# Loading the last two expert matrices of a round in sixteen transfers of eight partitions

### What is the reference?

```python
def expert_block(args):
    xb, e = args
    return (jax.nn.silu(xb @ w_gate[e]) * (xb @ w_up[e])) @ w_down[e]
```

### What was edited?

The last turn of the load loop is taken out of the loop and written out. In it the last two loads, up and down of expert 63, are each issued as 16 transfers of 8 partitions, 128 KB each, on a semaphore of their own. When all 16 have landed, the sync engine raises the ring's semaphore by 16 in their place. TensorE's code is unchanged.

```diff
+        last_in = [sem("last_up_in"), sem("last_down_in")]
...
+            def load_in_rows(n, expert, signal):
+
+                for at in range(0, P, 8):
+                    rows = slice(at, at + 8)
+                    sp.dma_start(ring[rows, n % RING, :], source(n, expert)[rows, :]).then_inc(signal, 16)
+
+            def load_turn(first_expert, experts_before, ending=False):
 
                 for n in range(LOADS):
                     if n < RING:
                         wait_used(LOADS - RING + n, experts_before - RING)
                     else:
                         wait_used(n - RING, experts_before)
-                    load(n, first_expert)
+                    if ending and n >= LOADS - 2:
+                        load_in_rows(n, first_expert + RING - 1, last_in[n - LOADS + 2])
+                    else:
+                        load(n, first_expert)
+
+            def pass_on(n, signal):
+                sp.wait_ge(signal, 16 * (P // 8))
+                sp.sem_inc(ring_in[n % RING], 16)
...
-            with sp.Fori(2, EXPERTS // RING) as turn:
+            with sp.Fori(2, EXPERTS // RING - 1) as turn:
                 load_turn(turn * RING, turn * RING)
+            load_turn(EXPERTS - RING, EXPERTS - RING, ending=True)
+            for k in range(2):
+                pass_on(LOADS - 2 + k, last_in[k])
```

More of the change, by code:

```diff
@@ L495, in wait_used @@
                 sp.wait_ge((gate_psum, up_psum, down_psum)[what], experts_before + (e + 1))
-            def load_turn(first_expert, experts_before):
+            def load_in_rows(n, expert, signal):
[3 more added lines that the diff above has]
+            def load_turn(first_expert, experts_before, ending=False):
                 for n in range(LOADS):
```

### Where does the old version spend its time?

How to read it: one execution, slowest core, us unless ns; L and a number is a source line. 1 busy time by engine, 2 the same in 40 slices (tenths; PEclk the granted TensorE clock), 3 DMA queues, 4 the chain that set the end, 5 groups by cost and what they waited for, 6 DMA issues and landing times.

```text
span 1238.9 us, 30033 instructions
## 1 busy us (share of the span) xinstructions
PE 982.2 (79%) x13342; PEld 708.3 (57%) x13342; DVE 372.9 (30%) x870; ACT 261.4 (21%) x630; POOL 93.8 (8%) x94
## 2 busy tenths in 40 slices
PE   7899999998997877677777777777777687768777
PEld 6677777776665555455545455455554455446454
DVE  5675445446322212121212121212122121212123
ACT  7345555445111101110111011011101110111010
POOL 0000353441000000000000000000000000000000
PEclk9999999999999889898889988999899898998999
DMA  8121116507999999999999999999999999999994
GB/s 304 68 103 68 69 35 239 204 1 276 428 426 424 427 427 425 425 427 425 425 424 426 425 427 425 426 427 426 426 425 427 425 425 426 425 426 426 425 388 169
DMA packets 36101, 428.82 MB, mean 346 GB/s; under 512 B 3968, under 2 KB 4096, under 8 KB 11008
## 3 DMA queue, kind: packets, MB, share of 16 engines
q1 hardware_dynamic: 35968, 426.73, 82.2%
HBM read 424.62 MB, written 2.10 MB: 344 GB/s over the span
## 4 chain that ended last, share of the span: by engine, by line
DMA 44%; PE 43%; DVE 4%; issue 4%; ACT 3%; SPq 1%; DVEq 0%
DMA ring<-w_down 41%; PE bank L842 8%; PE bank L863 7%; PE bank L801 6%; PE bank L796 6%; PE bank L554 3%; PE bank L556 3%; PE bank L555 3%; DMA ring<-w_up 2%; PE bank L631 1%; PE bank L644 1%; PE bank L660 1%; DVE slot_lo L1084 1%; DMA regions<-x 1%; PE bank L707 1%
## 5 line engine op out<-in xcount | busy, mean ns | idle before, releaser
L842 PE MATMUL bank<-ring,regions 128*32 128x128 f32 x8192 | 251.0, 277 | 61.0 <-DMA ring<-w_up 59.9
L842 PEld LDWEIGHTS bank<-ring,regions 128*32 128x32 f32 x8192 | 221.4, 111 | 125.7 <-DMA ring<-w_up 71.4
L863 PE MATMUL bank<-ring,regions 128*32 128x256 f32 x2048 | 164.4, 475 | 94.4 <-DMA ring<-w_down 70.1
L863 PEld LDWEIGHTS bank<-ring,regions 128*32 128x32 f32 x2048 | 82.0, 131 | 149.7 <-issue 108.3
L801 PE MATMUL bank<-regions 128*128 128x512 f32 x272 | 138.2, 635 | 27.7 <-issue 27.7
L796 PEld LDWEIGHTS bank<-regions 128*128 128x128 f32 x1024 | 128.8, 204 | 35.5 <-issue 35.5
L1359 DVE COPY regions<-bank 32x256 f32<-32x256 f32 x128 | 54.3, 424 | 295.4 <-PE bank L863 294.5
L796 PE MATMUL bank<-regions 128*128 128x128 f32 x1024 | 141.0, 294 | 0.0
L1057 ACT ACTIVATE regions<-bank 128x128 f32<-128x128 f32 x64 | 17.7, 277 | 534.3 <-PE bank L842 534.3
L1341 DVE TENSOR_TENSOR regions<-regions,bank 128x512 f32<-128x512 f32 x136 | 93.3, 686 | 71.1 <-PE bank L801 69.4
L1355 DVE TENSOR_TENSOR regions<-regions,bank 128x128 f32<-128x128 f32 x64 | 18.4, 288 | 283.5 <-ACT regions L1057 283.5
(11 more groups left out here) (144 smaller groups left out, 790.5 us busy)
## 6 DMA issues: line engine op xcount, KB each, us to landing
ring<-w_gate SPq DMA_DIRECT2D x64, 2048.0 KB, 37.5
ring<-w_up SPq DMA_DIRECT2D x63, 2048.0 KB, 36.7
ring<-w_down SPq DMA_DIRECT2D x62, 2048.0 KB, 35.6
ring<-w_pairs SPq DMA_DIRECT2D x24, 512.0 KB, 4.5
ring<-w_down SPq DMA_DIRECT2D x4, 1024.0 KB, 6.9
ring<-x_turned SPq DMA_DIRECT2D x8, 256.0 KB, 6.8
ring<-w_pairs SPq DMA_DIRECT2D x8, 256.0 KB, 6.9
regions<-x SPq DMA_DIRECT2D x4, 512.0 KB, 10.9
```

What stands on the lines that cost most here:

```text
L842: last = mm(bank[2 + u % 2][SLOTS * j:SLOTS * (j + 1), what * P:(what + 1) * P], xT[:, b, k, SLOTS * e:SLOTS * (e + 1)], ring[:, piece_of( ...
L863: last = mm(bank[6][SLOTS * q:SLOTS * (q + 1), 0:256], hiddenT[:, SLOTS * j:SLOTS * (j + 1)], ring[:, piece_of(n_down, first_turn), j * D ...
```

### What were the times without the change?

| | |
|---|---|
| time, median of 3 (lowest to highest) | 1244.94 us (1243.96 to 1245.11) |
| the profiled execution: its time / span of the trace | 1241.0 us / 1238.9 us |
| PE busy | 982.2 us (79%) |
| DMA queue q1: bytes, share of 16 engines | 426.73 MB, 82.2% |
| chain that ended last | DMA 44%, PE 43%, DVE 4%, issue 4% |
| transfers of down matrices | x62, 2048 KB each, 35.6 us from issue to landing (median) |

### What was predicted before the run?

Weights arriving by DMA were taken to pace the experts to the end. Removing 1.03 us before up and 0.44 us before the down product gave 1.5 us, hence 1243.5 us, range 1242.0 to 1256.0.

### Faster or slower?

The edit cost 2.5% of the run time.

| | before | changed |
|---|---|---|
| median (lowest to highest) | 1245.03 us (1243.96 to 1246.26), 4 runs | 1275.64 us (1275.23 to 1277.12), 4 runs |
| span of the profiled execution | 1238.9 us | 1273.7 us |

The ratio is 1.0252, 95% interval 1.0234 to 1.027: 30.6 us slower.

The account below looks back on a forecast made before the run.

Parts of the forecast that it names:

- From 1203 us on, eight engines are done and eight are some 19 us behind: Last loads, about 1203 to 1222 us: busy share 5 tenths at 218 GB/s, read as half the engines finished, half behind.
- All the small transfers run on the one half or on the other: Up and down of expert 63: on the half ahead, both land before TensorE asks; on the half behind, the kernel slows.
- two short waits: Expert 63: the 1.03 us wait before up, and 0.44 us of the 1.60 us gap from hiddenT to the down product.
- Slower by 9.6 us if the carriers are behind: Small transfers on the half behind: 4.2 MB at 218 GB/s take 19.2 us instead of 9.6; 1254.5 us in all.
- Eight engines on the same eight partitions hold each other up: SBUF writes of the small transfers: at a quarter of 218 GB/s they need 77 us, ending some 45 us later.
- The passing-on of the two signals by the sync engine is hidden: Sync engine raising the ring's semaphore: costs nothing if up and down land early; otherwise a few tenths of a us.

### Why was the prediction wrong?

The prediction was 1243.5 us, no difference beyond 0.2%; measured were 1275.64 us, 30.6 us more than before.

**The main cause.** When the last loads run, eight of the 16 DMA engines are done some 19 us before the other eight. The small transfers, of eight partitions each, run on eight engines, the carriers: six of them ahead and two behind. They did not simply fill the idle time of the engines ahead; they slowed the engines that were behind. With each of the two matrices put back as one transfer, and the unrolled turn and the passing-on kept, the kernel took 1245.32 us against 1243.59 us before (ratio 1.0008, interval 0.9992 to 1.0024). The 30 us are three things of about 10 us each (10.5, 9.9 and 9.6):

1. Rows for partitions 64 to 127 run beside the regular loads, in one transfer each, of the engines behind, and each of the two takes 1.25 us for a 16 KB row instead of 0.61. When the eight rows of a transfer lay four partitions apart, the gate matrix of expert 63, a regular load, still landed 10.5 us late. With only the rows for partitions 0 to 63 of the two matrices loaded, the others left out, there was no delay (1243.02 us against 1244.63 before); with only those for 64 to 127 the kernel took 1255.68 us. That they meet on the way into SBUF, and not in reading memory, is argued and not shown.
2. Eight engines write eight neighbouring partitions at the same time. That delays gate by 10 us more: it landed 45.2 us after the first load of the last turn of eight experts in the changed kernel, 35.3 us with partitions four apart, 24.8 us before. It is the writing side: with only the rows in memory four apart the kernel took 1272.9 us, with only the partitions in SBUF four apart 1264.47 us.
3. The two carriers that are behind bring 32 rows each, of 0.61 us, after gate where each engine brought 16: 19.3 us from gate to the last landing instead of 9.7, at 53 GB/s and a DMA share of 0.13.

**Point by point.**

- *From 1203 us on, eight engines are done and eight are some 19 us behind.* Right: the 16 reports of one transfer fall into two groups of eight, 1192.4 to 1193.9 and 1212.9 to 1214.5 us for the gate matrix.
- *All the small transfers run on the one half or on the other.* Wrong: six carriers were ahead and two behind. Even where nobody was slowed, with only partitions 0 to 63 loaded, up came no earlier than before (up and down landed 4.8 and 9.7 us after gate), as its last rows came from those two.
- *Gate of expert 63 and all before it stay where they were, so that only two short waits go, 1.5 us in all.* This is the step that failed: the delay of the regular loads stood in the sum at nothing. Gate's product started at 1238.00 us instead of 1216.40, and the matrix landed 20.4 us later than before, counted from the first load of the last turn. I treated the idle engines as free bandwidth and did not ask whether the rows they bring slow the engines still at work.
- *Slower by 9.6 us if the carriers are behind.* The mechanism was real and its size right (9.6 us measured, though only two carriers were behind and not all eight), but as one term of three.
- *Eight engines on the same eight partitions hold each other up, to a quarter of their pace, near 1290 us.* The mechanism was real. Its size was off: rows took 1.0 to 1.5 us, about twice the usual 0.61 and not four times, and it also hit the regular loads, which I had not considered. The range to 1256 left it out.
- *The passing-on of the two signals by the sync engine is hidden.* The kernel with whole transfers and the passing-on agrees, at 1.0008 (0.9992 to 1.0024).

### What carries over to other kernels?

An engine that idles behind a DMA tail does not by itself mean spare bandwidth: ask which partitions the extra rows go to, and who is writing there. Here a high DMA busy share with a low rate (0.87 and 188 GB/s, where 1.01 had carried 427) went with engines that hold each other up, while a low share at full pace per engine (0.50 and 213 GB/s) went with some that have nothing to do. A transfer of eight partitions used eight engines here, each with one row, and was complete only when the slowest of them was; transfers of eight neighbouring partitions suffered from both.

### What did the runs show that was not expected?

- The gap between the two halves of the engines grows steadily. The distance from the eighth to the ninth report of one transfer in the kernel before is under 0.1 us at 299 us, 5.1 at 581, 11.5 at 894 and 17.5 at 1168. The instruction queue may be part of the cause: its 121 packets take 129 us in all, but only 101 of them, 108 us, lie between 299 and 1168 us. If they all ran on the eight engines behind that would be 13.5 us for each, less than the 17.5 seen. No run tested it, so the cause is open.
- The sync engine's issue of the small transfers slowed with the transfers. Timeline of the changed kernel, us and issues:

```profile
1186.34 8.20 SPq L502 DMA_DIRECT2D ring<-w_up  x16
1194.59 32.34 SPq L502 DMA_DIRECT2D ring<-w_down  x16
```

  With only partitions 0 to 63 the eight issues of down took 5.85 us. The long issue was not what slowed the rows: with only 64 to 127 the eight issues took 5.86 us, just as long, and the kernel was 12.7 us slower (1255.68 against 1243.02). Whether the slow rows held up the issue was not tested.
- TensorE, which waited more, had a lower clock: granted 0.67 from 1195 to 1236 us in the changed kernel. The 32 matmuls of the last down product, at 1257 us and after 5.27 us of idling, took 3.64 us at a granted clock of 0.50, and 1.93 us at 1.00 in the kernel before: the lower and the higher of its two levels, 1.2 and 2.4 GHz.
